# Expert mixer: the second table's rows one part of 32 experts behind the first's in place of two, ScalarE's small jobs moved, a third score buffer

**Profiler page.** One profiled execution on the slowest core, in us unless ns is written; L12 is line 12 of the kernel. 1 busy time (PEld: TensorE's weight loads), 2 busy tenths in 40 slices (PEclk: granted clock), 3 DMA queues, 4 the chain that ended last, 5 costly groups with the idle time before them and its releaser, 6 DMA issues.

```text
span 4943.8 us, 31613 instructions
## 1 busy us (share of the span) xinstructions
PE 3774.9 (76%) x9682; PEld 1511.4 (31%) x9682; DVE 2415.2 (49%) x5830; ACT 664.8 (13%) x1661; POOL 2051.6 (41%) x2169
## 2 busy tenths in 40 slices
PE   5698998997777767766778858789577777766778
PEld 1333333334322222222223335335222222222223
DVE  3222222233865566576752246117765566667630
ACT  1110101001011111111111121010111111111111
POOL 0000001010666666666665100003666666666664
PEclk7798898988899999999999975899899998998999
DMA  9712222123999999998999340217999999999996
GB/s 310 236 61 84 81 71 98 59 81 111 329 362 364 366 365 365 366 360 336 377 369 382 142 69 18 96 55 248 356 364 367 372 362 366 364 361 350 377 373 247
DMA packets 413675, 1287.86 MB, mean 261 GB/s; under 512 B 59636, under 2 KB 83348, under 8 KB 412509
## 3 DMA queue, kind: packets, MB, share of 16 engines
q0 software_dynamic: 309312, 1126.31, 60.5%
q1 hardware_dynamic: 95716, 157.07, 10.1%
q10 hardware_dynamic: 8500, 2.70, 0.2%
HBM read 1257.15 MB, written 28.79 MB: 260 GB/s over the span
## 4 chain that ended last, share of the span: by engine, by line
PE 39%; DVE 15%; POOL 15%; DMA 14%; issue 11%; another core or an unknown queue 4%; ACT 1%; SPq 1%; ACTq 0%; POOLq 0%; DVEq 0%
PE ps L1588 12%; PE ps L1444 8%; POOL arena L1142 7%; POOL w L1142 7%; DMA arena<-in_peer_v_dram,arena 6%; DVE w L1933 4%; PE ps L1566 4%; PE ps L1524 3%; PE ps L678 3%; DMA w<-in_peer_u_dram,arena 2%; DMA arena<-in_state_ret_dram 2%; DVE arena L1933 2%; PE ps L591 1%; DMA w<-in_w_ada_dram 1%
## 5 line engine op out<-in xcount | busy, mean ns | idle before, releaser
L1588 PE MATMUL ps<-arena 128*128 128x512 f32 x4096 | 2062.9, 638 | 797.8 <-DMA arena<-in_peer_v_dram,arena 510.3
L1933 DVE CUSTOM_DVE_ANT_0 w<-w,ps 128x1024 f32<-128x1024 f32 x896 | 1084.6, 1215 | 627.0 <-DMA w<-in_peer_u_dram,arena 520.5
L1588 PEld LDWEIGHTS ps<-arena 128*128 128x128 f32 x4096 | 747.2, 198 | 2089.5 <-DMA arena<-in_peer_v_dram,arena 1068.6
L1142 POOL DMA_INDIRECT arena<-in_peer_v_dram,arena x1040 | 992.4, 954 | 667.4 <-PE ps L1588 273.6
L1142 POOL DMA_INDIRECT w<-in_peer_u_dram,arena x912 | 871.5, 956 | 325.8 <-issue 258.6
L1327 ACT ACTIVATE arena<-ident,arena 128x128 f32<-128x128 f32 x1024 | 376.4, 396 | 1907.2 <-PE ps L1588 894.9
L1444 PE MATMUL ps<-w,hT 128*128 128x512 f32 (+1 forms) x960 | 415.7, 593 | 3.3 <-DVE arena L1765 2.9
L1086 POOL TENSOR_TENSOR rstd<-var,mhalf 128x5 f32<-128x5 f32 x5 | 5.9, 1186 | 822.8 <-DVE var L1632 822.8
L1566 PE MATMUL ps<-hT,w 128*128 128x512 f32 x512 | 278.6, 635 | 1.5 <-issue 1.5
L1102 POOL TENSOR_TENSOR rstd<-var,mhalf 128x4 f32<-128x4 f32 x4 | 4.1, 1024 | 623.7 <-DVE var L1730 623.7
L1444 PEld LDWEIGHTS ps<-w,hT 128*128 128x128 f32 (+1 forms) x960 | 161.2, 170 | 257.0 <-issue 257.0
(11 more groups left out here) (282 smaller groups left out, 2952.1 us busy)
## 6 DMA issues: line engine op xcount, KB each, us to landing
w<-in_w_ada_dram SPq DMA_DIRECT2D x48, 1024.0 KB, 7.6
w<-in_ret_w_in_dram SPq DMA_DIRECT2D x24, 1024.0 KB, 7.2
out_dram<-arena POOLq DMA_DIRECT2D x36, 512.0 KB, 3.3
arena<-in_peer_v_dram,arena POOLq DMA_INDIRECT x1040
arena<-in_state_ret_dram POOLq DMA_DIRECT2D x32, 512.0 KB, 4.8
w<-in_peer_w_q_dram SPq DMA_DIRECT2D x16, 1024.0 KB, 6.2
w<-in_peer_u_dram,arena POOLq DMA_INDIRECT x912
w<-in_ret_w_out_dram SPq DMA_DIRECT2D x8, 1024.0 KB
```

Source lines behind the costliest of these rows:

```text
L1142: pool.indirect_dma_start(ring[:, slot, :], None, table, bass.IndirectOffsetOnAxis(ap=index, axis=0)).then_inc(landed_sem[slot], 16)
L1588: mm = pe.matmul(ps[:, bank + half, :], diag[:, n % DIAGS], v_ring[:, n % RING, half * BW:(half + 1) * BW], start=(n % NE == 0), stop=(n % ...
L1933: dve.tensor_tensor_reduce(row, row, h_ps, 1.0, 0.0, ALU.mult, ALU.add, acts[:, j % 2, s:s + 1]).then_inc(u_used, 1)
```

**Old kernel.**

- median of 3 runs: 4952.75 us (4942.96 to 4954.93)
- profiled execution: 4945.32 us, span 4943.8 us, mean granted TensorE clock 0.899
- busy: PE 76%, DVE 49%, POOL 41%, ACT 13%
- gathers by their queue: 1126.31 MB, 60.5% of the 16 DMA engines' span

**Task.**

```python
def peer_block(xb, w_q, key1, key2, u_tab, v_tab):
    T = xb.shape[0]
    q = (xb @ w_q).astype(jnp.float32).reshape(T, PEER_HEADS, 2, PEER_DQ // 2)
    s1 = jnp.einsum('thd,hkd->thk', q[:, :, 0], key1.astype(jnp.float32))
    s2 = jnp.einsum('thd,hkd->thk', q[:, :, 1], key2.astype(jnp.float32))
    v1, i1 = lax.top_k(s1, PEER_TOPK)
    v2, i2 = lax.top_k(s2, PEER_TOPK)
    cand = (v1[..., :, None] + v2[..., None, :]).reshape(T, PEER_HEADS, PEER_TOPK * PEER_TOPK)
    cidx = (i1[..., :, None] * PEER_NKEYS + i2[..., None, :]).reshape(T, PEER_HEADS, PEER_TOPK * PEER_TOPK)
    top, sel = lax.top_k(cand, PEER_TOPK)
    eidx = jnp.take_along_axis(cidx, sel, axis=-1)
    gate = jax.nn.softmax(top, axis=-1)
    u = jnp.take(u_tab, eidx, axis=0)
    act = jax.nn.gelu(jnp.einsum('thkd,td->thk', u, xb).astype(jnp.float32))
    w = (gate * act).astype(xb.dtype)
    v = jnp.take(v_tab, eidx, axis=0)
    return jnp.einsum('thk,thkd->td', w, v)
```

**Patch.** The v gathers follow the u gathers by one part (LAG = 1). The scores get a third buffer, so that copying in pick p waits for pick p - 3 in place of p - 2. In ScalarE's part loop the token copy and the part's tanh come first, and scores and exponentials later. VectorE works out a part's weights after dot product 2 of the next part in place of 18, and the last part's ahead of the sample tokens' dot products.

```diff
--- before.py
+++ after.py
@@ -36,7 +36,7 @@
 CH = 32
 CHUNKS = TP * NE // CH
 PARTS = NE // CH
-LAG = 2
+LAG = 1
 SWITCH = LAG * CH
 DIAGS = 8
 SLOTS = TP * NE + NS
@@ -243,7 +243,7 @@
         acts_s2 = cut(NS)
 
         cut = Cut(modp[:, :, :].rearrange("p s n -> p (s n)"))
-        score = cut(2, 4, NK)
+        score = cut(3, 4, NK)
         cand = cut(2, TOPK * TOPK)
 
 
@@ -1295,9 +1295,9 @@
 
                     rows = ROWS[ORDER[p][0]]
                     act.wait_ge(score_ps, picked_at(layer, p))
-                    if p >= 2:
-                        act.wait_ge(top_done, picked_at(layer, p - 2))
-                    act.activation(score[0:rows, p % 2], ps[0:rows, 4 + p % 2, :].rearrange("p (c r) -> p c r", c=4),
+                    if p >= 3:
+                        act.wait_ge(top_done, picked_at(layer, p - 3))
+                    act.activation(score[0:rows, p % 3], ps[0:rows, 4 + p % 2, :].rearrange("p (c r) -> p c r", c=4),
                                    ACT.Copy).then_inc(score_done, 1)
 
                 def exponentials(p):
@@ -1339,24 +1339,24 @@
                         scores_in(1)
                     if n == 11:
                         scores_in(2)
-                exponentials(1)
+                        exponentials(1)
                 scores_in(3)
-                tanh_of(0)
-                exponentials(2)
                 for j in range(LAG, CHUNKS + LAG):
-                    tops = TOPS[j + 1] if j + 1 < CHUNKS else []
+                    tops = TOPS[j + 1] if 2 <= j < CHUNKS - 1 else []
+                    if j % PARTS == 0 and j < CHUNKS:
+                        tokens_row(j // PARTS)
+                    tanh_of(j - 1)
                     for s in range(CH):
                         diagonal(j - LAG, s)
-                        if s == 4 and j <= CHUNKS + 1:
-                            tanh_of(j - 1)
-                        if s == 14:
-                            for p in tops:
-                                scores_in(p)
-                        if s == 26 and j < CHUNKS:
+                        if s == 16 and j == CHUNKS:
+                            tanh_of(CHUNKS)
+                        if s == 20 and tops:
+                            scores_in(tops[0])
+                        if s == 25 and len(tops) > 1:
+                            scores_in(tops[1])
+                        if s == 29 and j < CHUNKS:
                             for p in TOPS[j]:
                                 exponentials(p)
-                    if j % PARTS == PARTS - 1 and j + 1 < CHUNKS:
-                        tokens_row((j + 1) // PARTS)
 
             peer(0)
             ssm_act(act, norm, transposed)
@@ -1774,7 +1774,7 @@
 
                 t, c = ORDER[p]
                 rows = slice(0, ROWS[t])
-                values, found, index = score[rows, p % 2], best[rows], besti[rows]
+                values, found, index = score[rows, p % 3], best[rows], besti[rows]
                 tops = topv[rows, p % 3]
                 dve.wait_ge(score_done, picked_at(layer, p))
                 for e in range(4):
@@ -1944,7 +1944,7 @@
                         if s == 10:
                             for p in (TOPS[j - 1] if j else [0]):
                                 softmax(layer, p)
-                        if s == 18 and j:
+                        if s == 2 and j:
                             chunk_out(j - 1)
                         if s == 24 and j == CHUNKS - 1:
                             dve.wait_ge(es_ps, layer + 1)
@@ -1953,13 +1953,13 @@
                     assert not tops
                     chunk_in(j)
 
+                chunk_out(CHUNKS - 1)
                 dve.memset(wgt_s, 0.0).then_inc(wz_zero, 1)
                 for b in range(NS):
                     dve.wait_ge(hb_ld[b % 2], 16 * (NS // 2 * layer + b // 2 + 1))
                     dve.wait_ge(u_ld[b], landed(layer, TP * NE + b))
                     dve.tensor_tensor_reduce(u_ring[:, b], u_ring[:, b], hb[:, b % 2], 1.0, 0.0, ALU.mult, ALU.add,
                                              acts_s[:, b:b + 1]).then_inc(u_used, 1)
-                chunk_out(CHUNKS - 1)
                 dve.wait_ge(es_done, 2 * (layer + 1))
                 dve.wait_ge(wz_zero, layer + 1)
                 dve.wait_ge(u_used, SLOTS * (layer + 1))
```

**Outcome.** The kernel needs nearly the same time, 0.47% more.

The changed kernel takes 4972.61 us (median of 17 runs, 4956.45 to 4989.85) against 4951.01 us (17 runs) for the kernel before: ratio 1.0047, 95% interval 1.0035 to 1.006. It is slower by about 22 us, some 0.5%. The profiled execution has a span of 4974.2 us against 4943.8 us.

The account below looks back on a forecast made before the run. Gathers of expert rows were taken to set the pace. Per layer 92.3 - 23 - 57 = 12 us slower, less about 9 for the third buffer, plus a few for new waits: about 17 us slower in total, 4,970 us, range 4,925 to 5,015.

Parts of the forecast that it names:

- The gathers' data sets the pace, so one part more of pairs costs a full part: Both expert mixers, both tables gathered in turn: one part more of these gathers adds 92.3 us a layer.
- The lone second part of the first table isn't fully won: Before the first pair: GpSimd waits for the last query projection until 1305, so pairs start 23 us earlier, not 54.
- The end gets 57 us shorter a layer: End of each layer's gathers: 32 lone gathers of the second table fall away, 32 x 1.8, about 57 us.
- The third buffer ends a wait worth 9 us a layer: ScalarE, where two parts with two picks each follow each other: the third score buffer wins about 9 us a layer.
- New waits cost only a few us: Each part's start: second table's ring stays full some 9 us, mostly covered by up to sixteen backlogged gathers; a few added.
- The forecast total of 17 us: Whole kernel: 3 to 12 us a layer lost, plus a few for new waits; about 17 us slower, 4,970 us.
- the lone stretches: Gathers of one table alone, each layer: pairs start 23 us earlier and the end loses about 57 us.
- The strongest way to the other side: Both layers' pairs: gaps in gather issue close, all run at 376 GB/s, about 4,890 us; chance of faster 0.25.

**Why the prediction was right, and which term was mis-sized.**

The main cause of the 22 us: gathering the second table one part behind the first instead of two costs about 40 us (the changed kernel with the lag put back to two, and the first part's tanh, the third pick's exponential and the first part's weights at their old places, ran at 0.9966 of the kernel before, the changed kernel at 1.0047), and the third score buffer gives back about 16 us (alone in the kernel before: 0.9968). A layer gets one part more of gathers from both tables ("pairs") and loses less than that in gathers of one table alone. The time (4,970 us forecast, 4972.61 measured) and the direction were right. Point by point:

- *The gathers' data sets the pace, so one part more of pairs costs a full part.* Right. The 15 parts of pairs take 92.3 us each in the first layer and 92.6 in the second, the 14 before took 92.3 and 91.7; the first layer's went at 362 GB/s with a DMA share of 0.95, before at 364 and 0.96. The Trainium skill, "DMA: Bandwidth & Descriptors", section "Bandwidth", derives 435 GB/s for the 16 SBUF ports that the DMA engines use, and gives about 358 GB/s as a core's share of HBM, which it says binds for transfers between HBM and SBUF. The pairs lie near the second figure; the 405 GB/s of the first layer's last 60 us lie above it, and there the measurement decides.
- *The lone second part of the first table isn't fully won, since the pairs wait for the query projection.* Right: after gather 31 GpSimd waits for 29.07 us, until 1306.54, with no traffic for 22 us of it, and pairs start 24.8 and 27.7 us earlier where 23 was forecast, counted from the first gather of each layer. Shortening the projection in both kernels turned the changed kernel from 0.47% slower to 0.57% faster than the unchanged one. So the hole is worth 51 us in two layers, more than the whole loss.
- *The end gets 57 us shorter a layer.* Right: 57.5 and 57.2 us.
- *The third buffer ends a wait worth 9 us a layer.* Right: added alone to the kernel before, it won 7.8 us a layer.
- *New waits cost only a few us: the second table's ring of eight stays full for some 9 us at each part's start, and the backlog of gathers mostly covers that.* This is the mis-sized term. The forecast total of 17 us left 5 to 6 us a layer for it. Working the weights out after dot product 0 instead of 2 won 0.40%, 20 us, so these waits cost about 10 us a layer. The backlog did not cover them where VectorE stood still ahead of the weights, between steps of a pick, for up to 8.85 us during back-to-back gathers: GpSimd then waited up to 11.5 us for a slot of the second table's ring. That these pauses are what made the waits long is read from the traces, where all seven long waits go with such a pause; no run takes the pauses away. They stand in the trace before too, where no diagonal in the pairs waited for weights.

The terms as measured (a part of pairs, the earlier start, the end, the late weights, the third buffer) come to 2 x (92.3 - 26 - 57 + 10 - 8) = 23 us, beside the measured 22 us and the 30 us between the two profiled executions. The total was as near as it was partly by luck: the lone stretches gave 3 us a layer more than forecast, and the late weights took 4 to 5 us more.

The strongest way to the other side, later small jobs that close gaps in the issue and lift the pairs to 376 GB/s, did not happen: the pairs of the changed kernel went at 362 GB/s, and with the lag put back to two all moved jobs together do no more than the third buffer alone (0.9966 against 0.9968).

**What to carry to other kernels.**

Overlapping two streams earlier pays only where the shared resource has room: here a part less of lone gathers had to be bought with a part more of pairs at the same GB/s, so only the stretches below full rate counted. Before a buffer is used earlier, ask who still holds it: the buffer of the query projection's weights was in use for 29 us after the changed order wanted it. And a shorter lag can put an engine's irregular pauses on the path that a longer one hid; the place of the producing step has then to move ahead of them. Here the change of one number, the dot product after which the weights are worked out, was worth 20 us.

**What was not expected of the hardware.**

VectorE stands for up to 8.85 us, between instructions of 0.3 to 0.9 us, while GpSimd issues gathers, one every 1.24 us, and goes on 1.9 us after the last of them (2433.52 + 0.94 to 2436.35). Dot products between gathers keep their 1215 ns. The Trainium skill, "SBUF — State Buffer", section "Who interferes with whom", says that VectorE and GpSimd share one pair of ports under an exclusive lock, and that a VectorE instruction with at most one SBUF input, outside the two-port modes, does not contend. The pause of 8.85 us stands ahead of a MAX8 with one input and behind a MATCH_REPLACE8 with two; another, of 8.20 us in the second layer, stands ahead of a SCALAR_TENSOR_TENSOR and also behind a MATCH_REPLACE8. The traces don't separate which instruction is held, and no run here isolated it.

The projection's length reached further than the weight buffer: through ScalarE's copies it also paced the first part of gathers, in the kernel before 60.8 us with the full projection and 50.4 us with three eighths of most of its products left out, in both layers about 10 us.
